# Gathering expert results in two steps: fixed-slot rows during the surplus packs, the rest after the last store

## The diff under test

The gather of the smaller slots is split. Once the fixed packs are stored and the surplus experts' last weights have landed, five gathers fetch the smaller slots' rows with a bounds check at slot 1536, so that an index beyond it is passed over. After the last store, for each tile, a second gather by `latei` fetches only those passed over before (VectorE adds 65536 to every index up to 1536, which puts it out of bounds), and then the larger slots' rows follow as before. The destination of the smaller slots' rows moves to other pages of memory, a wait on ScalarE ahead of tile 3 goes away, and VectorE adds the smaller slot's row first.

```diff
+        latef, latei = cut(1970, 2, NT), sb("latei", [P, NT], U32)
...
-        GY = [[page(34 + 2 * t + a, D) for a in range(2)] for t in range(NT)]
+        GY = [[[page(34 + t, D), page((50, 51, 52, 18 + 4 * l, 19 + 4 * l)[t], D)] for t in range(NT)] for l in range(2)]
+        OUT_OF_RANGE = 65536.0
...
+                order(V_.tensor_scalar(latef[:, 0, :], slotf[:, 1, :], NE * BASE + 0.5, OUT_OF_RANGE, ALU.is_lt, ALU.mult))
+                order(V_.tensor_tensor(latef[:, 1, :], latef[:, 0, :], slotf[:, 1, :], ALU.add))
+                V_.tensor_copy(latei[:, :], latef[:, 1, :]).then_inc(ES["late"], 1)
...
                 def combine(t):
-                    a, b = GY[t]
-                    dve.wait_ge(ES["gat"][t], (32 if t < NT - 1 else 16) * (l + 1))
-                    order(V_.tensor_tensor(X[:, t, :], X[:, t, :], a, ALU.add))
+                    a, b = GY[l][t]
+                    dve.wait_ge(ES["gat"][t], (48 if t < NT - 1 else 32) * (l + 1))
+                    order(V_.tensor_tensor(X[:, t, :], X[:, t, :], b, ALU.add))
...
+                for j in range(2):
+                    pool.wait_ge(PK["yst"][j], y0 * 16)
+                pool.wait_ge(PK["ldn"][4], (y1 + HELD[4] + 1) * 16)
+                nc.gpsimd.tensor_tensor(mark[:, :], mark[:, :], mark[:, :], ALU.add).then_inc(ES["late"], 1)
+                pool.wait_ge(ES["sc"], 2 * NT * 16 * (l + 1))
+                pool.wait_ge(ES["late"], 2 * l + 2)
+                for t in range(NT):
+                    pool.indirect_dma_start(GY[l][t][1], None, ys_d[0:1 + NE * BASE], bass.IndirectOffsetOnAxis(ap=sloti[:, 1, t:t + 1], axis=0),
+                                            bounds_check=NE * BASE, oob_is_err=False).then_inc(ES["gat"][t], 16)
                 for j in range(2):
                     pool.wait_ge(PK["yst"][j], (trips + y0) * 16)
                 nc.gpsimd.tensor_tensor(mark[:, :], mark[:, :], mark[:, :], ALU.add)
-                pool.wait_ge(ES["sc"], 2 * NT * 16 * (l + 1))
                 for t in range(NT):
-                    if t == 3:
-                        pool.wait_ge(s_partc, 3 * l + 4)
-                    for a in range(2):
-                        pool.indirect_dma_start(GY[t][a], None, ys_d, bass.IndirectOffsetOnAxis(ap=sloti[:, a, t:t + 1], axis=0))\
-                            .then_inc(ES["last"] if t == NT - 1 and a == 1 else ES["gat"][t], 16)
+                    pool.wait_ge(ES["gat"][t], (48 * l + 16) if t < NT - 1 else (32 * l + 16))
+                    pool.indirect_dma_start(GY[l][t][1], None, ys_d, bass.IndirectOffsetOnAxis(ap=latei[:, t:t + 1], axis=0),
+                                            bounds_check=ROWS, oob_is_err=False).then_inc(ES["gat"][t], 16)
+                    pool.indirect_dma_start(GY[l][t][0], None, ys_d, bass.IndirectOffsetOnAxis(ap=sloti[:, 0, t:t + 1], axis=0))\
+                        .then_inc(ES["last"] if t == NT - 1 else ES["gat"][t], 16)
```

More of the change, by code:

```diff
@@ L95, in sems @@
             return [sem(f"{name}{i}") for i in range(n)]
-        mem = sb("mem", [P, 53 * PG + 8])
+        mem = sb("mem", [P, 53 * PG])
         tab = sb("tab", [P, T_END])
@@ L380, in moe_sems @@
         def moe_sems():
-            names = "logit score route pos sc".split()
+            names = "logit score route pos sc late".split()
             m = {n: sem(f"s_e_{n}") for n in names}
@@ L608, in bc_weights @@
                                  .rearrange("p k (g n) -> g p k n", g=SG)[g]).then_inc(s_wbc, 16)
-            sp.wait_ge(ES["gat"][0], 32)
+            sp.wait_ge(ES["gat"][0], 48)
             x_weights(0)
@@ L1102, in _ @@
             fill(6, 7, 320, 192)
-            pe.wait_ge(ES["gat"][0], 32)
+            pe.wait_ge(ES["gat"][0], 48)
             fill(6, 19, 320, 192)
@@ L2168, in combine @@
                             cols = slice(h * D // 2, (h + 1) * D // 2)
-                            V_.tensor_tensor(X[:, t, cols], X[:, t, cols], b[:, cols], ALU.add).then_inc(ES["x2"], 1)
+                            V_.tensor_tensor(X[:, t, cols], X[:, t, cols], a[:, cols], ALU.add).then_inc(ES["x2"], 1)
                         return
-                    V_.tensor_tensor(X[:, t, :], X[:, t, :], b, ALU.add).then_inc(ES["x2"], 1)
+                    V_.tensor_tensor(X[:, t, :], X[:, t, :], a, ALU.add).then_inc(ES["x2"], 1)
                 def scaled(t):
@@ L2518, in moe @@
                 y0 = PACKS // 2 if l == 0 else trips_of(pool, 0) + PACKS
+                y1 = 0 if l == 0 else trips_of(pool, 0) + HELD[4]
+                for j in range(2):
[7 more added lines that the diff above has]
+                                            bounds_check=NE * BASE, oob_is_err=False).then_inc(ES["gat"][t], 16)
                 for j in range(2):
```

## The computation

```python
def moe(h, router_w, router_b, w_gate, w_up, w_down):
    scores = jax.nn.sigmoid((t @ router_w).astype(F32))
    ...
    _, idx = lax.top_k(jnp.where(in_grp, biased, -jnp.inf), TOP_K)      # 2 of 16 experts per token
    ...
    hg = jnp.einsum('td,edf->tef', t, w_gate)
    hu = jnp.einsum('td,edf->tef', t, w_up)
    act = jax.nn.silu(hg) * hu * gates[..., None].astype(t.dtype)
    out = jnp.einsum('tef,efd->td', act, w_down)
...
xp = xp + g2p * moe(adaln(xp, norm2_g[layer], sh2p, sc2p), ...)
xs = xs + g2s * moe(adaln(xs, norm2_g[layer], sh2s, sc2s), ...)
```

## The kernel as it stood

| what | us |
|---|---|
| median of three runs | 1533.47 |
| profiled execution's own time | 1530.19 |
| its span | 1528.4 |
| TensorE busy | 1446.7 (95%) |
| VectorE busy | 744.4 (49%) |
| GpSimd busy | 176.8 (12%) |
| layer 1: last pack's store issued, and its transfer | 1499.68, 2.64 |
| layer 1: last add of the residual (two halves) begins | 1524.41 |
| layer 0: last pack's store issued, and its transfer | 648.61, 3.10 |
| layer 0: TensorE turns tile 0, then tile 1, from | 666.49, 671.10 |
| layer 0: filler matmuls between those two | 3.09 |
| layer 0: TensorE turns tiles 2, 3, 4 from | 675.18, 679.08, 682.45 |

### Its profile

How to read it: one execution, slowest core, us unless ns; L and a number is a source line. 1 busy time by engine, 2 the same in 40 slices (tenths; PEclk the granted TensorE clock), 3 DMA queues, 4 the chain that set the end, 5 groups by cost and what they waited for, 6 DMA issues and landing times.

```text
span 1528.4 us, 19704 instructions
## 1 busy us (share of the span) xinstructions
PE 1446.7 (95%) x7585; PEld 773.9 (51%) x7585; DVE 744.4 (49%) x1267; ACT 513.1 (34%) x1205; POOL 176.8 (12%) x177
## 2 busy tenths in 40 slices
PE   6999899999989999999999999999999999899992
PEld 4444544444455333386557567567565445633331
DVE  1143566563453343258667667676662033533333
ACT  4112445542121111154483483573660011111111
POOL 0121100000002000020230320410410100200002
PEclk9999999999999999989999999999999999999996
DMA  9601999886058999782343143243174112899995
GB/s 345 250 1 54 344 314 355 270 281 224 8 200 342 407 418 404 310 302 65 119 138 105 61 138 110 69 124 111 41 273 182 58 67 83 351 405 419 407 404 220
DMA packets 129985, 335.47 MB, mean 219 GB/s; under 512 B 8711, under 2 KB 44448, under 8 KB 119648
## 3 DMA queue, kind: packets, MB, share of 16 engines
q1 hardware_dynamic: 109046, 272.11, 48.8%
q0 software_dynamic: 8496, 31.33, 5.5%
q10 hardware_dynamic: 12352, 30.79, 5.1%
HBM read 281.92 MB, written 52.27 MB: 219 GB/s over the span
## 4 chain that ended last, share of the span: by engine, by line
PE 83%; DVE 5%; DMA 4%; ACT 3%; issue 2%; POOL 2%; SPq 1%; POOLq 0%; ACTq 0%; DVEq 0%
PE ps L1021 13%; PE ps L1170 11%; PE ps L1337 9%; PE ps L1226 9%; PE ps L802 7%; PE ps L1042 7%; PE ps L969 5%; PE ps L747 2%; PE ps L1316 2%; DMA mem<-in_mod_w 2%; PE ps L893 2%; PE ps L877 2%; PE ps L1308 2%; PE ps L1005 2%; PE ps L995 1%
## 5 line engine op out<-in xcount | busy, mean ns | idle before, releaser
L1021 PE MATMUL ps<-mem 128*32 128x512 f32 (+1 forms) x1408 | 198.1, 594 | 2.1 <-ACT mem L1526 2.1
L1170 PE MATMUL ps<-mem 128*128 128x320 f32 x616 | 169.9, 433 | 0.6 <-ACT mem L1672 0.6
L1226 PE MATMUL ps<-mem 128*128 128x512 f32 x320 | 144.6, 592 | 0.0
L1337 PE MATMUL ps<-mem 128*128 128x512 f32 x320 | 139.0, 593 | 0.4 <-DVE mem L2314 0.4
L1170 PEld LDWEIGHTS ps<-mem 128*128 128x128 f32 x616 | 115.3, 190 | 46.2 <-ACT mem L1672 0.9
L1021 PEld LDWEIGHTS ps<-mem 128*32 128x32 f32 (+1 forms) x1408 | 59.0, 117 | 123.3 <-issue 123.1
L802 PE MATMUL ps<-mem 128*128 128x512 f32 x240 | 106.6, 601 | 0.6 <-DVE mem L1853 0.6
L1042 PE MATMUL ps<-mem 128*32 128x512 f32 (+1 forms) x704 | 101.9, 595 | 2.9 <-ACT mem L1540 2.9
L1337 PEld LDWEIGHTS ps<-mem 128*128 128x128 f32 x320 | 60.2, 190 | 73.8 <-issue 73.1
L1687 ACT ACTIVATE mem<-mem,small 128x128 f32<-128x128 f32 x320 | 95.1, 390 | 5.5 <-DMA mem<-cum_rows 5.5
L1226 PEld LDWEIGHTS ps<-mem 128*128 128x128 f32 x320 | 59.3, 190 | 65.7 <-issue 65.0
(11 more groups left out here) (359 smaller groups left out, 2048.4 us busy)
## 6 DMA issues: line engine op xcount, KB each, us to landing
mem<-in_mod_w SPq DMA_DIRECT2D x24, 2048.0 KB, 13.0
mem<-in_expert_w_gate SPq DMA_DIRECT2D x40, 1024.0 KB, 10.3
mem<-in_expert_w_up SPq DMA_DIRECT2D x40, 1024.0 KB, 13.5
mem<-in_expert_w_down SPq DMA_DIRECT2D x40, 1024.0 KB, 15.4
mem<-cum_rows SPq DMA_DIRECT2D x40, 512.0 KB, 4.8
slot_results<-mem ACTq DMA_DIRECT2D x28, 512.0 KB, 7.9
mem<-slot_rows ACTq DMA_DIRECT2D x26, 520.0 KB, 9.9
slot_rows<-mem SPq DMA_DIRECT2D x24, 520.0 KB
```

Source lines behind the costliest of these rows:

```text
L1021: last = nc.tensor.matmul(ps[c:c + w, 2 + j, :], XGT[j][:, k, c:c + w], GUW[l][m][:, :, k, :], start=(k == 0), stop=(k == KD - 1))
L1170: last = nc.tensor.matmul(ps[:, bank, 0:HALF], w[:, k, :], x[:, k, :], start=(k == 0), stop=(k == HK - 1))
L1226: last = nc.tensor.matmul(ps[:, ZBANK[t], :], HT[:, k, t * P:(t + 1) * P], WZ[2 * k // KD][:, k % (KD // 2), :], start=(k == 0), stop=(k = ...
L1337: last = nc.tensor.matmul(ps[:, 4 + (n + 1) % 4, :], YT[b][:, k, t * P:(t + 1) * P], w[:, k, :], start=(b == 0 and k == 0), stop=(b == 1 a ...
```

## Forecast, written ahead of the run

Behind each layer's last store only gathers remain, queued with output stores on nearly busy DMA engines. Gains of 3.7 (layer 1) and 1.8 (layer 0) less 0.3 make 5.2 us, hence 1528.3 us, range 1525.3 to 1532.5.

## Measured

Run time stayed within half a per cent, up by 0.40%.

| what | before | after |
|---|---|---|
| median, us (20 runs each) | 1533.33 (1531.73 to 1538.71) | 1539.68 (1535.67 to 1549.98) |
| ratio, 95% interval | | 1.0040 (1.0029 to 1.0050) |
| profiled execution's own time / span, us | 1530.19 / 1528.4 | 1539.70 / 1537.8 |
| layer 0: VectorE begins to write the last pack's result, to the start of the next mixer's first large product (the 512-column matmuls that follow the step products) | 40.4 | 45.0 |
| layer 1: VectorE begins to write the last pack's result, to the end of the span | 30.1 | 32.5 |

The kernel is slower by 0.40%, 6.1 us of 1533.3 by the ratio (the two medians differ by 6.4); it was forecast to be 5.2 us faster. The two profiled executions differ by 9.4 us.

The account below looks back on a forecast made before the run.

Parts of the forecast that it names:

- the row of issues stays: Behind the last store: ten gathers remain, as each tile still gets a late one; last issue stays at about 1515.6.
- half the bytes let the last gather land in 5 us in place of 8.8, 3.7 us gained: Layer 1, behind the last store: fewer bytes relieve the DMA queue, so the last gather lands sooner, gaining 3.7 us.
- there is room for the early gathers, ending near 1501, before the last store has landed: Layer 1: DMA engines idle most of 10 us after weights land near 1490; five 1.25 us issues plus 4.3 us fit.
- layer 0 gains 1.8 us: Layer 0: tiles 1 and 2 lose gather waits, 2.5 us; TensorE's fillers and work per tile give part back, leaving 1.8.
- the three VectorE operations cost some tenths: VectorE, each layer: three small added operations may cost some tenths of a us; 0.3 us in the sum.
- The way to end slower: Passed-over rows cost as much as fetched ones; five checked issues longer by 0.77 us in either layer; 1540 us.

## Afterwards

### Why the prediction was wrong

**The main cause.** The change fetches the smaller slots' rows ahead but does not take their place out of the row behind the last store: each tile still has two gathers there, issued by GpSimd mostly 1.25 to 1.3 us apart, ten in 12.0 us (12.4 before). From the first of them to the end of the span it is 24.6 us, against 25.2 before. So the early fetch shortens nothing, and it makes the kernel slower because it runs beside the layer's last store, for which all gathers behind it wait. With the early gathers started some 9 us sooner against that store, all else kept, the kernel took 1534.5 us, 0.31% (4.8 us) below the changed kernel's 1539.7 us: most of the loss of 0.40%. With the five late gathers of each layer left out it took 1527.8 us, 0.82% (12.6 us) below the changed kernel and 0.42% below the kernel before, although the store still landed late. (Percentages, and the microseconds in brackets, are from ratios to runs of the kernel before that were timed beside each; differences of the medians come out up to 1.1 us apart from them.)

**That the row of issues stays: right.** The prediction said that ten issues remain and the last one keeps its place, and they did. It drew the wrong conclusion from it, that the bytes were then what could be gained.

**That half the bytes let the last gather land in 5 us in place of 8.8, 3.7 us gained: wrong; this step failed.** The last two of the larger slots' gathers took 7.6 us each. They are issued as late as before, and by then the output stores of the first tiles, 512 KB each, run beside them; the first three, issued ahead of those stores, landed in 4.4 to 5.1 us. The last gather was thus 1.2 us quicker, but tile 3's gather arrived 17.1 us after the first issue (16.5 before), and four operations of VectorE stand behind it, so the last adds began 20.7 us after the first issue and not 21.2: 0.5 us gained. Without the early gathers, but with the late ones still passing over most rows, the kernel measured 1.0013 of the one before (0.9997 to 1.0029); with whole rows fetched instead, by unchecked gathers, 0.9999 (0.9986 to 1.0012). The two differ in the bytes, in 0.05 us an issue for the check, and in three pages of memory cleared near the start. Fewer bytes behind the store gained nothing that can be measured. The forecast had named the output stores as part of the queue behind the 8.8 us, but its term took the whole queue away with half of the gathers' bytes, and the stores stay.

**That there is room for the early gathers, ending near 1501, before the last store has landed: wrong, and the second step that failed.** It is the one that turned a missing gain into a loss. Even by the prediction's own numbers they ran across the store issued at 1499.7; it gave that no price. In the profile the weights landed 8 us ahead of the store's issue, not 10, the first gather came 1.1 us after that, and the last was issued at 1504.9 and landed in 6.2 us, at 1511.1, across the store of 1506.7. The store took 5.57 us in place of 2.64, and in layer 0, where the mixer's small loads ran there too, 7.06 in place of 3.10. The late gathers wait for just this store. The Trainium skill, "DMA: Bandwidth & Descriptors", section "Queues, rings and completion order", states that each DMA engine takes turns between the queues that have work for it, packet by packet; the trace agrees so far, with the store on one queue slowed from 2.64 to 5.57 us beside gathers on another that were issued ahead of it.

**That layer 0 gains 1.8 us: wrong in sign.** The stretch from the last pack's result to the next mixer's first large product grew from 40.4 to 45.0 us. 4.0 us are the store; 0.7 of them are there without early gathers too: the store took 3.8 us in each of the three kernels that left them out. Tiles 1 and 2 were to lose their waits of 1.26 and 1.27 us; tile 1 did, and tile 2 waited 3.99 us, as its gather took 9.0 us beside the mixer's weights, whose load starts when tile 0 is complete. With the late gathers left out TensorE waited for no tile and the stretch was 40.1 us, in spite of a store of 7.5 us.

**That the three VectorE operations cost some tenths: not seen.** With these operations, the moved pages and the new order of the adds kept, but every row fetched behind the store as before, the kernel measured 0.9999 of the one before.

**The way to end slower.** It was named as passed-over rows that cost as much as fetched ones, in transfers and issues, for 1540 us. That this lies near the measured 1539.7 us is luck: its own term, ten checked issues longer by 0.77 us, makes 1541.2, and its mechanism did not come. The issues did not grow: 1.00 us with the bounds check, 0.95 without. And the transfers were not it: with each late gather cut from 4 KB to 256 bytes a row, the kernel took 1539.5 us, 1.0030 (1.0015 to 1.0044) of the one before, not to be told from the changed kernel. A cost per passed-over row that does not depend on its size is not excluded. The real way, a collision ahead of the row and no shorter row behind it, was not named.

**The clock has a share.** TensorE's granted clock, the mean over an execution, had a median of 0.984 in the kernel before (53 executions timed beside the experiments) and 0.981 in the changed one (20). Among executions at 0.982 or 0.983 the medians are 1535.0 us (15 of the kernel before) and 1537.3 us (8 of the changed one): 2.4 us apart, not 6.1. The rest goes along with the lower clock. It was 0.981 to 0.982 in all five kernels with checked late gathers, also in those without the collision, and 0.984 to 0.985 in the three without them. Which wait of TensorE brings it down was not isolated.

The parts do not add up to one exact sum. Leaving out the early gathers took 0.27% off the changed kernel (0.16% in the run that cleared the memory at the very start), leaving out the late ones 0.82%; the intervals are about 0.1 to 0.17% to either side, and the effects meet in the same waits. Each profile is one execution, and the collision in layer 1 varies between them: the store took 5.57 us when it was issued 7.1 us behind the first early gather, 4.59 at 7.5 us (late gathers left out) and 2.93 at 9.2 us (narrow late gathers); in layer 0 it was slowed in all three, to 7.06, 7.5 and 6.25 us. What fixes the last gathers' landing when few bytes are about (9.0 us in the run without early gathers) was not isolated; that the output stores are the cause rests on the order of events in the traces.

### What to carry to other kernels

When a row of small DMA issues ends a stage, count the issues that remain in it, not the bytes: a gather that mostly passes its rows over takes its 1.3 us of the issuing engine like any other, and holds back all that follow it. Work moved into a gap of the DMA engines has to be over, landing included, when the transfer that everything waits for is issued; here it was not, and that store took 2.9 us more in one layer and 4.0 us in the other. A fix-up pass for a few rows (here 0.24 MB of 5.2 MB in both layers together, as the gather queue moved 31.10 MB without the late gathers and 31.34 with them) pays only if it takes fewer issues than it saves; skipping it where it is empty, or one issue for all tiles, are ways that no run here tried.

### What the runs showed of the hardware

- A bounds-checked indirect gather whose rows nearly all lie out of range still takes GpSimd 1.00 us, against 0.95 us unchecked, and landed in 2.1 us at the least, 6.7 and 8.0 us among other traffic. The count of bytes read from DRAM goes up by its full rows (281.92 to 287.17 MB), while the gather queue's bytes do not (31.33 to 31.34 MB).
- The changed kernel's times spread more, 1535.7 to 1550.0 us, with mean granted clocks of 0.983 to 0.978; the one without late gathers ran from 1524.9 to 1529.9 at 0.985 to 0.987. In the profile of the narrow gathers TensorE waited 2.82 us for tile 1, until 675.8; each row of the windows view gives the stretch, its length, the busy us of TensorE, its weight load, VectorE, ScalarE and GpSimd, then TensorE's granted clock as a share of 2.4 GHz (a mean between its levels of 1.2 and 2.4 GHz), the DMA share and GB/s:

```profile
668.00:674.00 6.00, 5.00 (x34) 4.68 (x32) 2.25 (x3) 3.52 (x9) 1.77 (x2) 1.00 1.04 377
674.00:680.00 6.00, 4.18 (x20) 4.18 (x21) 5.89 (x11) 3.62 (x10) 0.00 (x0) 0.62 1.10 360
680.00:687.00 7.00, 7.00 (x37) 6.91 (x37) 4.21 (x7) 4.13 (x11) 0.00 (x0) 0.60 0.62 252
```

  Its step products after that took 3.51 and 2.69 us where the next ones took 1.90. A wait for a gather can so cost more than its own length; how often that happens was not measured.
